# Second mixers: the pooling input's load before the second compression layer's, and that layer's products inside the pooling input's

**Profile.** How to read it: one execution, slowest core, us unless ns; L and a number is a source line. 1 busy time by engine, 2 the same in 40 slices (tenths; PEclk the granted TensorE clock), 3 DMA queues, 4 the chain that set the end, 5 groups by cost and what they waited for, 6 DMA issues and landing times.

```text
span 972.8 us, 12407 instructions
## 1 busy us (share of the span) xinstructions
PE 923.9 (95%) x5076; PEld 565.5 (58%) x5076; DVE 461.0 (47%) x983; ACT 250.8 (26%) x482; POOL 43.4 (4%) x39
## 2 busy tenths in 40 slices
PE   6999988998999999988999999999997999999995
PEld 5855667645444444337998866668886444444332
DVE  4554567544222222227578947864756322222224
ACT  2421334210000000016345564444442000000002
POOL 1012420100000000000000000000000000000000
PEclk9999999998999999997999999999998999999999
DMA  9352603436999999994563333348796699999994
GB/s 366 142 210 94 259 1 149 198 117 271 430 425 428 425 428 428 423 428 195 212 262 133 129 131 120 105 173 329 294 377 247 278 425 426 428 428 426 425 428 170
DMA packets 21071, 276.45 MB, mean 284 GB/s; under 512 B 2448, under 2 KB 2704, under 8 KB 3856
## 3 DMA queue, kind: packets, MB, share of 16 engines
q1 hardware_dynamic: 21008, 275.57, 69.4%
HBM read 274.51 MB, written 1.05 MB: 283 GB/s over the span
## 4 chain that ended last, share of the span: by engine, by line
PE 81%; DMA 9%; DVE 7%; ACT 2%; issue 1%; POOL 0%; POOLq 0%; SPq 0%; DVEq 0%; ACTq 0%
PE bank L1191 19%; PE bank L1207 9%; DMA more_slots<-in_w_dn 7%; PE bank L671 6%; PE bank L714 4%; PE bank L716 4%; PE bank L715 4%; PE bank L686 3%; PE bank L1393 3%; PE bank L1048 2%; PE bank L1162 2%; PE bank L749 2%; PE bank L750 2%; PE bank L751 2%; PE bank L1164 2%; PE bank L1227 1%
## 5 line engine op out<-in xcount | busy, mean ns | idle before, releaser
L1191 PE MATMUL bank<-more_slots,experts 128*64 128x512 f32 x656 | 145.7, 594 | 0.5 <-DVE experts L1980 0.5
L1980 DVE TENSOR_TENSOR weight_rest<-weight_ring,w_hi 128x1024 fp32r<-128x1024 f32 (+1 forms) x72 | 84.0, 1193 | 52.5 <-ACT w_hi L1788 52.3
L1191 PEld LDWEIGHTS bank<-more_slots,experts 128*64 128x64 f32 x656 | 47.1, 137 | 89.4 <-issue 88.8
L1207 PE MATMUL bank<-more_slots,experts 128*64 128x512 f32 x400 | 89.3, 595 | 1.9 <-DMA more_slots<-in_w_dn 1.9
L1980 DVE TENSOR_TENSOR resid<-resid,bank 128x512 f32<-128x512 f32 x72 | 45.2, 682 | 82.8 <-PE bank L1228 73.9
L1788 ACT ACTIVATE w_hi<-weight_ring 128x1024 fp32r<-128x1024 f32 (+1 forms) x72 | 71.8, 1032 | 43.2 <-DMA weight_ring<-in_w_in 21.3
L1191 PE MATMUL bank<-weight_ring,experts 128*64 128x512 f32 x368 | 82.4, 594 | 0.0
L1742 ACT ACTIVATE yg_hi<-bank 128x512 fp32r<-128x512 f32 x32 | 17.4, 595 | 250.2 <-PE bank L1207 250.2
L1988 DVE SCALAR_TENSOR_TENSOR experts<-experts,bank 128x512 f32<-128x512 f32 x32 | 22.9, 715 | 115.9 <-issue 64.4
L1980 DVE TENSOR_TENSOR yg_lo<-bank,yg_hi 128x512 fp32r<-128x512 f32 x32 | 20.6, 685 | 110.5 <-ACT yg_hi L1742 110.5
L714 PE MATMUL bank<-w_hi,x_lo 128*128 128x512 f32 (+1 forms) x176 | 69.8, 397 | 0.7 <-DVE x_lo L1988 0.7
(11 more groups left out here) (368 smaller groups left out, 1446.1 us busy)
## 6 DMA issues: line engine op xcount, KB each, us to landing
more_slots<-in_w_gu SPq DMA_DIRECT2D x41, 2048.0 KB, 17.3
more_slots<-in_w_dn SPq DMA_DIRECT2D x25, 2048.0 KB, 24.6
weight_ring<-in_w_gu SPq DMA_DIRECT2D x23, 2048.0 KB, 19.4
weight_ring<-in_w_mg SPq DMA_DIRECT2D x8, 2048.0 KB, 8.0
weight_ring<-in_w_dn SPq DMA_DIRECT2D x7, 2048.0 KB, 22.2
weight_ring<-in_w_in SPq DMA_DIRECT2D x6, 2048.0 KB, 9.5
weight_ring<-in_w_in_a SPq DMA_DIRECT2D x5, 2048.0 KB, 7.6
weight_ring<-in_w_out SPq DMA_DIRECT2D x4, 2048.0 KB, 7.8
```

Of the source, the lines that this page charges most:

```text
L1191: t = e.matmul(f.ap[H64[y], :], xg[:, 4 * h + d, 64 * y:64 * y + 64], w[:, y, d, :], start=h == 0 and d == 0, stop=h == 1 and d == 3)
L1207: t = e.matmul(f.ap[H64[y], :], m.hidT[s][:, 2 * h + j, 64 * y:64 * y + 64], w[:, y, j, n * 512:(n + 1) * 512], start=h == 0 and j == 0, s ...
L1980: return e.tensor_tensor(o, a, b, op)
```

**Starting point.**

| | before |
|---|---|
| median of three runs, us | 972.46 (972.28 to 977.11) |
| profiled execution, us (its span) | 974.79 (972.8) |
| TensorE busy | 923.9 us, 95% |
| VectorE busy | 461.0 us, 47% |
| ScalarE busy | 250.8 us, 26% |
| chain that ended last | PE 81%, DMA 9%, DVE 7%, ACT 2% |

**Reference program.**

```python
proj = h @ w_in
u, v, gate_b, rec_b, q, kv, nsa_g, xd, mg = jnp.split(proj, cuts, axis=-1)
y_a = gmlp_mixer(u, v, ...)
y_b = rglru_mixer(gate_b, rec_b, ...)        # a causal convolution of rec_b first
y_c = nsa_mixer(q, kv, nsa_g, ...)
y_d = pool_mixer(xd, pool_w, pool_scale)     # trailing means minus the token, a linear map
...
hid = jax.nn.gelu(jnp.einsum('cbgnf,cgfe->cbgne', flat, cmp_w1))   # in nsa_mixer
kvc = jnp.einsum('cbgne,cged->cbgnd', hid, cmp_w2)
```

**Patch.** The pooling input's load is issued before the second compression layer's; since slots follow the order, it takes the slot of `q` (before: of the first compression layer), and the second compression layer's takes the first layer's. The second layer's products stand between the second and third quarter of the pooling input's instead of between the recurrence input's and the sparse scores; the sums over both layers stand one step later, after the third quarter instead of the first. `split_channels` takes a table of such insertions.

```diff
-MIX2_LOADS = (["vg", "kv", "q", "cmp0", "rec", "cmp1", "xd", "gate", "v", "u"]
+MIX2_LOADS = (["vg", "kv", "q", "cmp0", "rec", "xd", "cmp1", "gate", "v", "u"]
...
-            def split_channels(name, quarter=None, between=None):
+            def split_channels(name, between={}):
...
-                    if c == quarter:
-                        between()
+                    if c in between:
+                        between[c]()
...
             compress_layer(0)
             split_channels("rec")
-            compress_layer(1)
...
-            split_channels("xd", 0, compress_sums)
-            split_channels("gate", 1, compress_end)
+            split_channels("xd", {1: lambda: compress_layer(1), 2: compress_sums})
+            split_channels("gate", {1: compress_end})
...
-            split_channels("u", 1, lambda: compress_turn(1))
+            split_channels("u", {1: lambda: compress_turn(1)})
```

**After the run.** The kernel now needs 0.74% more time.

| | before | after |
|---|---|---|
| median of six runs, us | 974.64 (972.28 to 978.59) | 981.37 (978.98 to 986.05) |
| ratio after to before | | 1.0074, 95% interval 1.0045 to 1.0103 |
| profiled execution, us (its span) | 974.79 (972.8) | 978.98 (977.1) |
| TensorE busy | 923.9 us, 95% | 924.6 us, 95% |
| VectorE, ScalarE busy, us | 461.0, 250.8 | 461.3, 250.9 |

The kernel is slower by 0.74%, about 7.2 us (the two medians alone lie 6.7 us apart; the ratio's interval reaches from 4.4 to 10.0 us). The two profiled executions differ by only 4.2 us (4.3 us in their spans). The one after was 3.3 us ahead when it came to the end of q's products, in parts of the program that the change doesn't touch: 1.4 us of that it already had at the start of the second mixers (441.00 against 442.36), and most of the rest falls where the granted clock was 0.83 from 440 to 450 us, 0.50 before.

What follows compares the result with a forecast made beforehand. The prediction took TensorE to bound the kernel around the change. It summed 972.5 + 5.6 (gate's late start) - 0.3 (VectorE's slack) = 977.8 us, range 975.9 to 979.8.

Steps and rivals of the forecast that it cites:

- That the loads' order is harmless: At the second mixers' loads: they are early enough, with the pooling input's now landing first; no cost was given.
- The chain through ScalarE and VectorE: Behind the second layer's sums (499.8): last quarter's subtraction ends at 502.4, convolution at 510.1, ScalarE's first pooling copy at 512.1.
- The stall before the second hidden sum: On TensorE: that sum gets the first sparse scores' bank and waits about 2 us, 502.6 to 504.5, hidden in what follows.
- The 5.6 us at the gate's start: The gate's products wait for their second bank, beginning at about 512.3 instead of 506.7; TensorE loses 5.6 us.
- 0.3 us returned by VectorE's slack: After the gate's late start, VectorE's slack returns perhaps 0.3 us; nothing later has idle time to absorb the rest.

Runs made afterwards that it cites:

- the kernel with all three edits: The change with the old banks, ScalarE's last-quarter rounding before its copy of the second layer's sums, and layer and sums a quarter earlier: section 41.07 us, ratio 1.0023.

**Why the prediction was right in its mechanism and too low in its size.**

The forecast was slower by 5.3 us (5.6 lost before the gate input's products, 0.3 returned), 977.8 us with a range of 975.9 to 979.8. Measured were 981.37 us against 974.64 for the kernel before, a ratio of 1.0074 (1.0045 to 1.0103), about 7.2 us more. The way was right, the time is outside the range.

**The main cause.** The second compression layer's products were moved into the pooling input's. Its sums are thereby late for engines whose order was not changed, and the six banks that are handed out in turn fall on other users, so that TensorE waits for those engines: 1.72 us before the second hidden sum (a sum over the compression layers' products) and 2.77 us before the gate input's first product, where there had been one wait of 0.96 us, now 0.26. The section from the end of q's to the end of the gate input's products took 48.89 us, 41.63 before, 7.26 us more, as much as the whole kernel lost. With the old banks given back it took 45.59 us; with ScalarE also rounding the pooling input's last quarter ahead of its copy of the second layer's sums 43.62; with the layer and the sums also one quarter earlier 41.07. The three shares are 3.30, 1.97 and 2.55 us, each as taken in this order (the earlier quarter alone gave 4.36); together 7.8, since the old wait goes with them, and part of the clock's cost below is within them. For the whole kernel the earlier quarter won nothing that can be seen: the stretch behind the section became 2.2 us longer with it, and the ratio to the kernel before was 1.0020 (1.0000 to 1.0041) without it and 1.0023 (1.0010 to 1.0036) with it.

**That the loads' order is harmless** held. With the two loads swapped and nothing else, the kernel took 1.0017 (0.9997 to 1.0037) of the time before, and the old wait of 0.96 us was gone. The forecast had called the loads early enough; for v's load that is not quite so, since it now waits for the pooling input's products, but with the change as made the wait behind it, before the compression scores, stayed at 0.31 us.

**The chain through ScalarE and VectorE** held step by step. Behind the end of the recurrence input's products (491.0 in the forecast, 487.9 in the trace after) the last quarter's subtraction was to end at 11.4 us and ended at 11.3; the convolution's last tap was to end at 19.1 and ended at 19.0; the gate input's first product was to come at 21.3 and came at 21.1. The stall before the second hidden sum, forecast at about 2 us, was 1.72.

**The 5.6 us at the gate's start** held as well: its first product came 21.14 us behind that end, and 506.67 - 491.20 = 15.47 us behind it before. That is 5.67 us.

**The step that failed** is what the forecast put behind the gate's late start: 0.3 us returned by VectorE's slack and nothing lost. Nothing came back, and a term was left out, taken as nothing without a reason: TensorE's granted clock. After the waits of 1.72 and 2.77 us it fell from 1.00 to a mean of 0.60 from 503 to 507 us and 0.58 from 509 to 513 us, so it stood for most of both stretches at its level of 1.2 GHz instead of 2.4. The first drop cost nothing, since the products it slowed were followed by a wait; the second slowed the gate's first quarters: from its first product to its end the section took 14.19 us, before 12.60. With 48 unused products in the two waits the clock stayed at 1.00, the gate's first product stayed at 21.14 us, and the section took 47.39 us: 1.50 us for the clock. From the gate's first product to its end it then took 12.69 us, so nothing was returned there. The terms are then 5.67 + 1.50 = 7.17 of the 7.26 us measured. The Trainium skill, page "TensorE: Matmul & The Clock Gate", section "HAM oscillation — how this bites in real kernels", describes a kernel in which idle time from waits for loads throttles the array, so that the work behind it starts at half rate. The traces agree that a wait brings the throttle, with 21 products from 509 to 513 us with the change and 36 with the waits filled. They differ in the start: the products behind the two waits ran at full rate for 1.3 and 0.5 us before they slowed.

**The base.** The forecast added its sum to 972.5 us, the median of three runs; six runs gave 974.64. So 2.1 of the 3.6 us by which the forecast was low are the base's spread and no fault of the mechanism. The same 5.3 us on the base of six would be 979.9, just outside the range as well; the 1.5 us of the clock bring it to 981.4.

**What to carry to other kernels.**

When work is moved on one engine, write down for every buffer handed out in turn who had it before and who frees it afterwards: here the longest wait was for a bank whose reader, a copy, stands on ScalarE behind three roundings of the gate's quarters, a square, an exponential and a tanh, and the profile called it only "issue". Then look at what the other engines, in their unchanged order, do behind the moved result; a copy that has become late holds up all that stands behind it. And allow, at every new wait of TensorE, for what the granted clock may take back in the products after it, unless those are followed by another wait.

**What was not expected of the hardware.**

- The half clock followed some waits of TensorE and not others of like length. After 1.72 us (with the change) the products went from 0.12 to 0.21 us apart 1.3 us later. After 0.95 us before the compression scores the clock was 0.86 in the 5 us around the wait in the kernel with all three edits; after 0.84 us at the same place, with only the two loads swapped, it stayed at 1.00, and it did so after waits of 0.62 and 1.44 us before the gate's quarters with the old banks and ScalarE's order turned. Why is open.
- The half clock can be free. In the 4 us up to 507 us it was 0.60 and moved nothing, because the gate's first product came 21.14 us behind the recurrence input's end with the clock low and with it held at 1.00.
- Executions differ by several us from places far from the change: 972.28 to 978.59 us in six of the kernel before. At the start of the second mixers (440 to 450 us), where the two kernels do the same, the granted clock was 0.50 in the profile before and 0.83 in the one after. The profiles of all the experiments take 1.1 to 1.6 us longer than the kernel before from the second output projection's load to the end (the change: 0.4). This was not followed up and stays open, and with it how much of the 0.23% that the kernel with all three edits is slower lies there.
